# The norm ahead of the key projection: full-width rows of the mean square replaced by five columns with tokens on partitions

## The diff under test

The mean square is summed with tokens on partitions: each block of 128 columns of the squares becomes the weights of a product with two columns of ones, and five such blocks fill five pairs of columns of one bank. Logarithm, exponential and Newton step work on these five columns. Five products spread the root back over all partitions: the column, repeated 128 times as weights, times the identity, into two banks that `normed` reads directly; ScalarE copies them to `RB` behind the loop. The squares of tiles 12 and 13 are added by VectorE in place of GpSimd, the first half of unit 1's weights is written ahead of the last square, the sum of unit 1's weights moves into the last output tile, both ScalarE tables are loaded by explicit instructions (one more in every head), and the 72 idle products become 10 and 14.

```diff
+NORM_COLS = [slice(P * r, P * r + P) for r in range(TOK // P)] + [slice(TOK - P, TOK)]
+COLUMN_STEPS = 17
...
-            for m in range(12, NK):
+            for m in range(12, NK - 1):
                 outa_blocks(m, 0, NK)
+            outa_blocks(NK - 1, 0, 13)
+            block_sum(U_KV + 1, 1, B3[:, 300:301])
+            outa_blocks(NK - 1, 13, NK)
 
 
             def mean_square():
-                for q, x in enumerate((sqa[:, 0, :], acc[:], sqa[:, 1, :])):
-                    pe.wait_ge(acc_done, NK - 2) if q == 1 else pe.wait_ge(sq_a, NK - 1 + q // 2)
-                    for c, b in enumerate((B0, B1)):
-                        last = mm(b[:, 0:HALF], ones[:], x[:, c * HALF:(c + 1) * HALF], start=(q == 0), stop=(q == 2))
+                for q, x in enumerate((acc[:], sqa[:, 0, :], sqa[:, 1, :])):
+                    if q:
+                        pe.wait_ge(sq_a, NK - 2 + q)
+                    else:
+                        pe.wait_ge(acc_done, NK - 2)
+                    for r, cols in enumerate(NORM_COLS):
+                        last = mm(B3[:, 2 * r:2 * r + 2], x[:, cols], ones[:, 0:2], start=(q == 0 and r == 0), stop=(q == 2),
+                                  skip_group_check=True)
                 last.then_inc(ms_done, 1)
+
+            def norm_rows():
+                pe.wait_ge(rs_dve, COLUMN_STEPS)
+                for r in range(NT):
+                    mm(B0[:, COLS[r]], rs_c[:, r:r + 1].broadcast_to([P, P]), ident, start=True, stop=True)
+                mm(B1[:, 0:EXT], rs_c[:, NT:NT + 1].broadcast_to([P, P]), ident[:, P - EXT:P], start=True,
+                   stop=True).then_inc(bc_done, 1)
...
-            block_sum(U_KV + 1, 1, B3[:, 300:301])
             mean_square()
             pe.wait_ge(pp_free[1], 8 + KVP // 2)
-            keep_clock(PP[1][:, 1, 0:2 * P], 72)
+            keep_clock(PP[1][:, 1, 0:2 * P], 10)
+            norm_rows()
+            keep_clock(PP[1][:, 1, 0:2 * P], 14)
...
+                nc.scalar.preload_act_table_set("exp_and_others")
...
+            nc.scalar.preload_act_table_set("natural_log_exp_and_others")
             for m in range(12, NK):
-                high(m + 1)
                 if m < NK - 1:
+                    high(m + 1)
                     total(m + 2)
                 for n in range(4 * (m - 12), 4 * (m - 11)):
-                    if n == NK - 2:
+                    if n == NK - 3:
+                        high(NK)
                         total(NK + 1)
...
                     A(sqa[:, n % 2, :], H[:, n, :], ACT.Square).then_inc(sq_a, 1)
-            unit_high(kv_unit_at(1), 1, (0,))
-            A(wjunk[:, 0:1], eps_c, ACT.Ln)
-            act.wait_ge(n_dve, 2)
-            A(RB[:], acc[:], ACT.Ln).then_inc(n_act, 1)
+                    if n == NK - 2:
+                        unit_high(kv_unit_at(1), 1, (0,), used=NK + OUT_A3 + NK - 2)
+            act.wait_ge(ms_done, 1)
+            A(lg_c, B3[:, 0:2 * (NT + 1):2], ACT.Ln, bias=eps_c, scale=1.0 / DM).then_inc(n_act, 1)
             act.wait_ge(n_act, 1)
-            A(RB[:], RB[:], ACT.Exp, scale=-0.5).then_inc(n_act, 1)
+            A(rs_c, lg_c, ACT.Exp, scale=-0.5).then_inc(n_act, 1)
...
+            nc.scalar.copy(RB[:, 0:SEQ], B0[:])
+            nc.scalar.copy(RB[:, SEQ:TOK], B1[:, 0:EXT]).then_inc(rb_ready, 1)
+            nc.scalar.preload_act_table_set("exp_and_others")
...
+            def add_square(n):
+                dve.wait_ge(sq_a, n + 1)
+                dve.wait_ge(acc_done, n)
+                TT(acc[:], acc[:], sqa[:, n % 2, :], ALU.add).then_inc(acc_done, 1)
+
+            outa_add(NK - 1, 0)
+            unit_scale(kv_unit_at(0), 0, 1, B2[:, 300:301])
+            add_square(NK - 4)
+            unit_low(kv_unit_at(0), 0, (0,))
+            outa_add(NK - 1, 1)
+            unit_low(kv_unit_at(0), 0, (1,))
+            unit_scale(kv_unit_at(1), 1, 1, B3[:, 300:301])
+            outa_add(NK - 1, 2)
+            add_square(NK - 3)
+            outa_add(NK - 1, 3)
...
-            dve.wait_ge(ms_done, 1)
+            unit_low(kv_unit_at(1), 1, (0,))
+            dve.wait_ge(n_act, 1)
             cn = Tally(n_dve)
-            for c_, b in enumerate((B0, B1)):
-                cn.link(dve, TS(acc[:, c_ * HALF:(c_ + 1) * HALF], b[:, 0:HALF], 1.0 / DM, EPS, ALU.mult, ALU.add))
+            cn.link(dve, TS(ms_c, B3[:, 0:2 * (NT + 1):2], 1.0 / DM, EPS, ALU.mult, ALU.add))
             cr = Tally(rs_dve, c.value)
-            unit_low(kv_unit_at(1), 1, (0,))
             dve.wait_ge(n_act, 2)
-            newton(RB[:], acc[:], x2[:, 0, :], cr)
-            dve.sem_inc(rb_ready, 1)
+            newton(rs_c, ms_c, nt_c, cr)
...
-                STT(out=xs[:, n % 4, :], in0=H[:, n, :], scalar=GV[:, g + n:g + n + 1], in1=RB[:], op0=ALU.mult,
+                STT(out=xs[:, n % 4, :], in0=H[:, n, :], scalar=GV[:, g + n:g + n + 1], in1=norm_row, op0=ALU.mult,
                     op1=ALU.mult).then_inc(t_ready_x, 1)
...
+            dve.wait_ge(bc_done, 2)
+            norm_row = BS.rearrange("p b n -> p (b n)")[:, 0:TOK]
...
+            dve.wait_ge(rb_ready, 2)
+            norm_row = RB[:]
```

More of the change, by code:

```diff
@@ L1240, in unit_sum, with unit_high @@
                 A(wjunk, x, ACT.Square, accum_out=WSUM[:, j % 2:j % 2 + 1]).then_inc(w_summed, 1)
-            def unit_high(at, j, cs=(0, 1), half=None):
+            def unit_high(at, j, cs=(0, 1), half=None, used=None):
                 act.wait_ge(w_step, W_STEPS * at[0] + 2)
-                if half is not None:
+                if used is not None:
+                    act.wait_ge(proj_done, used)
+                elif half is not None:
                     act.wait_ge(pair_half, half)
@@ L2357, in _ @@
             last_head(HEADS - 1)
-            for m in range(12, NK):
+            for m in range(12, NK - 1):
                 outa_add(m, 0)
-                unit_scale(outa_unit_at(m + 1), m + 1, 3 if m < NK - 1 else 1, B2[:, 300:301])
+                unit_scale(outa_unit_at(m + 1), m + 1, 3, B2[:, 300:301])
                 for nn in range(1, 4):
@@ L2364, in _ @@
                     outa_add(m, nn)
+            def add_square(n):
[12 more added lines that the diff above has]
+            outa_add(NK - 1, 3)
             dve.wait_ge(state_out, 16 * HEADS)
-            unit_scale(kv_unit_at(1), 1, 1, B3[:, 300:301])
-            dve.wait_ge(ms_done, 1)
+            unit_low(kv_unit_at(1), 1, (0,))
+            dve.wait_ge(n_act, 1)
             cn = Tally(n_dve)
-            for c_, b in enumerate((B0, B1)):
-                cn.link(dve, TS(acc[:, c_ * HALF:(c_ + 1) * HALF], b[:, 0:HALF], 1.0 / DM, EPS, ALU.mult, ALU.add))
+            cn.link(dve, TS(ms_c, B3[:, 0:2 * (NT + 1):2], 1.0 / DM, EPS, ALU.mult, ALU.add))
             cr = Tally(rs_dve, c.value)
-            unit_low(kv_unit_at(1), 1, (0,))
             dve.wait_ge(n_act, 2)
-            newton(RB[:], acc[:], x2[:, 0, :], cr)
-            dve.sem_inc(rb_ready, 1)
+            newton(rs_c, ms_c, nt_c, cr)
             def normed(g, n, base):
                 dve.wait_ge(h_ready, base + n - 3)
-                STT(out=xs[:, n % 4, :], in0=H[:, n, :], scalar=GV[:, g + n:g + n + 1], in1=RB[:], op0=ALU.mult,
+                STT(out=xs[:, n % 4, :], in0=H[:, n, :], scalar=GV[:, g + n:g + n + 1], in1=norm_row, op0=ALU.mult,
                     op1=ALU.mult).then_inc(t_ready_x, 1)
@@ L2920, in body @@
                             G.dma_start(d_, tile(H, n)).then_inc(x1_out[j], 16)
-                        if not more and j >= 2:
+                        if not more and (j >= 2 or not base):
                             continue
@@ L2929, in body @@
                         G.tensor_tensor(acc[:, 0:cols], acc[:, 0:cols], sqa[:, j % 2, 0:cols], ALU.add).then_inc(acc_done, 1)
-                    pool.wait_ge(acc_done, base * (NK - 2) // NK + 4 * i + (4 if more else 2))
+                    pool.wait_ge(acc_done, base * (NK - 2) // NK + 4 * i + (4 if more else 2 if base else 0))
                 with pool.Fori(0, NK // 4 - 1) as i:
```

## The computation

```python
def rmsnorm(x, g):
    xf = x.astype(jnp.float32)
    y = xf * lax.rsqrt(jnp.mean(xf * xf, axis=-1, keepdims=True) + RMS_EPS)
    return (y * g.astype(jnp.float32)).astype(x.dtype)
...
def shared_kv(x, norm_kv, w_kv):
    B, L, _ = x.shape
    kv = rmsnorm(x, norm_kv) @ w_kv
    k, v = jnp.split(kv, [KV_WIDTH], axis=-1)
    return (k.reshape(B, L, N_KV_HEADS, HEAD_DIM), v.reshape(B, L, N_KV_HEADS, HEAD_DIM))
...
        if layer < N_A_LAYERS:
            i = layer
            x, s = gla_layer(x, gla_s0[i], norm_a[i], w_in_a[i], w_gk2_a[i], b_gk2_a[i],
                             onorm_a[i], w_out_a[i], gla_chunk)
            finals.append(s)
            if layer == N_A_LAYERS - 1:
                k_sh, v_sh = shared_kv(x, norm_kv, w_kv)
```

## Baseline

| what | value |
| --- | --- |
| time, median of 3 | 1759.64 us (1758.38 to 1759.8) |
| profiled execution | 1758.94 us, span 1757.3 us |
| granted TensorE clock, mean | 0.991 |
| TensorE products | 1709.8 us busy, 97% of the span |
| TensorE weight loads | 1334.2 us, 76% |
| VectorE | 1090.9 us, 62% |
| ScalarE | 897.2 us, 51% |
| GpSimd | 219.7 us, 13% |
| chain of waits that ended last | TensorE 91%, VectorE 5%, issue 2%, ScalarE 1% |

### One profiled run, no edit

One profiled execution on the slowest core, in us unless ns is written; L12 is line 12 of the kernel. 1 busy time (PEld: TensorE's weight loads), 2 busy tenths in 40 slices (PEclk: granted clock), 3 DMA queues, 4 the chain that ended last, 5 costly groups with the idle time before them and its releaser, 6 DMA issues.

```text
span 1757.3 us, 36436 instructions
## 1 busy us (share of the span) xinstructions
PE 1709.8 (97%) x14217; PEld 1334.2 (76%) x14217; DVE 1090.9 (62%) x2499; ACT 897.2 (51%) x1369; POOL 219.7 (13%) x305
## 2 busy tenths in 40 slices
PE   6999999999999999999999999999999999999996
PEld 4888876787677867786677777787777877778885
DVE  7634846585558556875766874666766667673433
ACT  7545642564345445543345664655665556564442
POOL 1410010111011101101106102011001100011111
PEclk8999999999999999999999999999999999999998
DMA  9523323552265316652545433233233332234432
GB/s 312 151 79 97 85 55 93 165 175 79 61 186 180 83 45 187 199 158 55 165 135 182 165 110 103 83 85 84 72 84 84 84 84 73 77 112 123 115 92 102
DMA packets 270549, 204.56 MB, mean 116 GB/s; under 512 B 8116, under 2 KB 254080, under 8 KB 269136
## 3 DMA queue, kind: packets, MB, share of 16 engines
q1 hardware_dynamic: 251200, 131.78, 27.0%
q0 software_dynamic: 19232, 71.13, 12.0%
HBM read 168.11 MB, written 38.80 MB: 118 GB/s over the span
## 4 chain that ended last, share of the span: by engine, by line
PE 91%; DVE 5%; issue 2%; ACT 1%; DMA 0%; POOL 0%; SPq 0%; POOLq 0%; DVEq 0%; ACTq 0%
PE PP L621 61%; PE PP L879 8%; PE PP L650 3%; PE BS L524 2%; PE B L1072 2%; PE BS L783 2%; PE B L754 2%; PE BS L718 1%; PE B L524 1%; PE BS L1031 1%; PE PP L1165 1%; DVE W L1882 1%; PE B L805 1%; PE BS L781 1%; DVE O L1887 1%
## 5 line engine op out<-in xcount | busy, mean ns | idle before, releaser
L621 PE MATMUL PP<-H,W 128*128 128x280 f16 (+1 forms) x8640 | 1052.4, 281 | 0.7 <-ACT AR L1593 0.7
L621 PEld LDWEIGHTS PP<-H,W 128*128 128x128 f16 x8640 | 833.6, 98 | 185.2 <-issue 20.0
L1251 ACT ACTIVATE W<-W,SCL 128x1024 f16<-128x1024 f32 x240 | 262.6, 1138 | 271.3 <-DVE SCL L1813 229.9
L1882 DVE SCALAR_TENSOR_TENSOR W<-W,SCL 128x1024 f16<-128x1024 f32 x240 | 309.5, 1299 | 120.0 <-ACT W L1251 115.8
L1240 ACT ACTIVATE wjunk<-W 128x2048 bf16<-128x2048 f32 x120 | 227.8, 1898 | 21.2 <-DMA W<-in_w_in_a 9.5
L879 PE MATMUL PP<-O,W 128*128 128x280 f16 x1536 | 189.3, 283 | 0.9 <-DVE O L1887 0.7
L879 PEld LDWEIGHTS PP<-O,W 128*128 128x128 f16 x1536 | 147.5, 98 | 40.8 <-issue 7.1
L1641 ACT ACTIVATE AR<-AR,QF 128x128 f32<-128x128 f32 x128 | 61.6, 482 | 59.7 <-DVE AR L2489 59.7
L2081 DVE SCALAR_TENSOR_TENSOR AR<-AR,B 128x512 f32<-128x512 f32 x32 | 23.9, 747 | 76.7 <-PE B L754 51.2
L621 PE MATMUL PP<-O,W 128*128 128x280 f16 x576 | 69.7, 282 | 0.5 <-DVE AR L2401 0.5
L1386 ACT COPY AR<-BS 128x512 f32<-128x512 f32 (+1 forms) x20 | 11.7, 585 | 110.2 <-PE BS L783 89.1
(11 more groups left out here) (362 smaller groups left out, 1918.5 us busy)
## 6 DMA issues: line engine op xcount, KB each, us to landing
W<-in_w_in_a SPq DMA_DIRECT2D x48, 1024.0 KB, 6.0
W<-in_w_in_b SPq DMA_DIRECT2D x32, 1024.0 KB, 6.0
out<-AR POOLq DMA_DIRECT2D x36, 512.0 KB, 4.3
AR<-in_state_gla POOLq DMA_DIRECT2D x32, 512.0 KB, 5.9
W<-in_w_out_b SPq DMA_DIRECT2D x16, 1024.0 KB, 5.9
W<-in_w_out_a SPq DMA_DIRECT2D x16, 512.0 KB, 5.4
W<-in_w_out_a SPq DMA_DIRECT2D x32, 256.0 KB, 3.9
W<-in_w_kv SPq DMA_DIRECT2D x8, 1024.0 KB, 6.0
```

The costliest lines, as they stand in the source:

```text
L621: last = mm(PP[j % 2][:, c, 0:cols], w[:, k, :], x[:, c * cols:(c + 1) * cols], start=s_, stop=e)
L1251: A(w_parts(j % 2)[0][:, ks], W[:, j % 2, ks], ACT.Copy, scale=SCL[:, j % 4, 0:1]).then_inc(w_hi, 1)
L1882: STT(out=low[:, ks], in0=W[:, j % 2, ks], scalar=SCL[:, j % 4, 0:1], in1=high[:, ks], op0=ALU.mult, op1=ALU.subtract).then_inc(w_ready, 1)
```

## Timing with the edit

Change in run time: +0.47%.

The changed kernel takes 1768.5 us (median of 5, 1765.85 to 1770.77), the kernel before 1759.8 us; the ratio is 1.0047 (95% interval 1.0036 to 1.0058). The profiled execution took 1765.99 us, so its span, 6.9 us above that of before, shows a loss at the small end.

A forecast was written before the change was run, and what follows sets the result against it. The prediction took the serial chain that TensorE waits for around the change as the bound: 1759.6 - 2.8 = 1756.8 us, plus 0.3 us for added table loads, gave 1757.1 us, between 1755.0 and 1759.6.

The forecast's parts named there:

- The chain between the last output tile and the first product of the key projection ends last, so what it loses, the span should lose.: Between 968.43 and 980.22 us TensorE waits for a serial chain; time cut from it was claimed to shorten the span equally.
- The normed tile starts 2.8 us earlier.: First normed tile ahead of the key projection: claimed to start at 975.0 us in place of 977.79, some 2.8 us earlier.
- the 1.4 us that I priced: Ten passes of column sums after the last square, at 0.13 us each, claimed to take about 1.4 us with hand-over.
- The spread of the root: Ten passes spreading the root ahead of the normed tile, claimed to take 1.4 to 1.9 us, ending at 974.9.
- Behind it the loop is unchanged, and the added copies of the root have slack.: Loop after the first normed tile: VectorE still sets its pace and the added root copies were claimed to cost nothing.
- The strongest way to a slower end is the clock, ten blocks at twice their time, 1765.9 us.: TensorE granted the lower clock: ten 0.88 us blocks take twice that, adding 8.8 us; any slower result had chance 0.09.

## Review

### Why the prediction was wrong

The main cause of the loss is a transfer that the change moved without touching its line. GpSimd's two copies of the key and value caches (1984 KB each) stand in its program behind the wait for the finished reciprocal root in `RB`. The old kernel finishes `RB` ahead of the normed tiles; the new one fills it behind them, as a copy. So the cache copies moved from 979 to 1001 us, onto the load of the weights of key-projection unit 4 (units counted from 0), for which ScalarE had no slack: it waited 1.06 us for it even before. At their old place the copies held up a load too, that of unit 3 (10.9 us from issue to landing), but that one was needed only 3 us after it landed. The load of unit 4 took 12.2 us from issue to use in place of 5.8, and TensorE then waited 5.53 us. With the copies put back early and the rest of the change left in, the kernel took 1761.27 us in place of 1768.5; the old kernel with nothing but late copies took 1768.94 us, from 1759.46. The move is so both needed for the bulk of the loss and enough for it.

Point by point:

- *The chain between the last output tile and the first product of the key projection ends last, so what it loses, the span should lose.* The first half held. The second holds only as long as the rest of the stage keeps its times. The semaphore that reports the finished root was also the start signal of a transfer.
- *The normed tile starts 2.8 us earlier.* The mechanism was right. The profiled execution gave 1.85 us, that of the kernel with the cache copies put back 0.2 us, because the granted clock falls to the lower level (1.2 of 2.4 GHz) between 970 and 974 us, at another moment in each of the four traces with two-column sums. In the one trace with 96 columns of ones in place of two (and the cache copies early, ScalarE's copies of the root late) the clock stayed up, and the first product came 2.95 us early. The column sums took longer behind the last square than the 1.4 us that I priced: the logarithm started 1.95 us behind it, as 20 passes of the two last squares queue up. The spread of the root took 2.3 us to the first normed tile, partly at the lower clock, and 1.6 where the clock stayed up.
- *Behind it the loop is unchanged, and the added copies of the root have slack.* This is the step that failed. The prediction gives no reason for the slack, and it leaves out what else waits for the semaphore that these copies raise: the two cache copies, and with them the 12.2 us of the load. And on ScalarE itself they had no slack either. From the first product of the key projection to that of its third unit it took 27.9 us in place of 26.8; with the cache copies early, and copies and table load moved behind the evacuation of the first two units' results, it took 26.8 us again, and the kernel 1758.98 us.
- *The strongest way to a slower end is the clock, ten blocks at twice their time, 1765.9 us.* The clock did fall just ahead of these blocks, but the blocks themselves, each 0.88 or 0.89 us as before, did not slow down; the fall takes back some of the gain. That 1765.9 us lies near the measured time is luck. The clock costs more elsewhere: TensorE idled 5.5 us for the late load, and the 96 products behind the idle time took 14.22 us in place of 11.60. With that wait filled by 48 products that nobody reads they took 11.60 us, and the kernel 1765.22 us.

Of the profiled loss of 6.9 us, then: 1.85 us gained, 1.1 lost to ScalarE's copies and table load, 5.1 lost to the late load (from 0.75 us early at 1009.46 to 4.36 late at 1026.61), 2.6 lost to the clock behind it. The median lies 2.5 us above the profiled execution; what those executions lost more was not traced. That the shorter chain is worth having shows only with all three side effects away (late cache copies, ScalarE's copies ahead of the third unit, the clock's fall in the sums), and barely: 0.9990 (0.9981 to 0.9999) of the time before, 1.6 us of the 3.0 by which the third unit starts early.

The Trainium skill has the rule that bears on the main cause, in "DMA: Bandwidth & Descriptors", section "Issuing engines are not separate DMA queues": DMAs of different issuing engines run on the same 16 DMA engines and interleave. The trace agrees that the issuing engine does not separate them: SyncE's load took 12.2 us beside GpSimd's copies, against 5.8. It shows no interleaving here: the load moved 0.03 MB of its 1 MB in the 6.5 us to 1014, and the copies took no longer than in the kernel before (13.5 and 14.6 us). Why it stood behind them stays open.

### What to carry to other kernels

When a change moves the moment at which a buffer is finished, list every wait on the semaphore that reports it, also on engines that the change does not mention, and ask of each transfer behind it what it will meet on the DMA engines. A load that is already waited for, by however little, has no room for a neighbour; one that lands microseconds ahead of its use has. And a wait of some microseconds on TensorE may be paid twice, since the products behind it can run at the lower clock.

### What the runs showed of the hardware that was not expected

- TensorE looked busy and still lost its clock. In the 2 us from 970 the changed kernel's trace shows 2.00 us of products, fp32 with two columns each, and from 974 the granted clock was 0.50; with the cache copies put back early it fell in the middle of the sums, which then took 3.69 us in place of 2.37. With 96 columns in the same 20 passes they took 2.40 us, and the clock stayed 1.00, in the one trace of it. So 94 more columns cost 0.03 us in 20 passes.
- A load did not share the DMA engines with copies issued 6 us ahead of it: from its issue at 1007.53 to 1012 us none of its packets started, and it landed 12.1 us after the issue, against 5.7 in the kernel before; the copies kept their times.
- A ScalarE table load cost 1.28 us and no more: put in by hand it started at 999.81 and the next activation at 1001.11; in the kernel before, which puts in none by hand, at 970.99 and 972.28. "ScalarE: Activation LUTs" of the Trainium skill, section "What ACT_TABLE_LOAD costs", gives the same 1283 ns and a drain of about 1380 ns beside it; no such gap shows on either side of these loads.
